# Rows of every weight block laid out in DRAM in turns of 16

## The chip, the cores and the metric

The kernel runs as one launch on all 8 cores of a Trainium2 chip. Its time is the device time of the slowest core in microseconds; the median of 3 runs of the kernel before is 794.99 us (785.08 to 798.49). The profile shows one further execution, read on core 4, its slowest.

## The reference: what is computed

One inference step of a two-layer trunk, D = 2048, in float32. Four cores work on 128 context tokens (32 rows of output each), four on 256 latent tokens (64 rows each). With `h` the normalised and modulated input of a layer:

```
shift, scale, gate = split(silu(cond) @ ada_w[layer] + ada_b[layer])      # ada_w[layer] is 2048 x 6144
layer 0:  qa, ka, va, qb, kb, vb, z = split(h @ attn_w_in)                # windowed and neighbourhood attention
          x += gate * ((attention * silu(z)) @ attn_w_out)
layer 1:  a, g, z = split(h @ conv_w_in)                                  # 31-tap depthwise conv, layer norm
          x += gate * ((silu(ln(conv(a * sigmoid(g)))) * silu(z)) @ conv_w_out)
y = rms_norm(x) * final_g
```

Every core needs all the weights: with the matrices that make shift, scale and gate 245 MB a core are read, for at most 384 token rows. The kernel is a stream of weights past few tokens.

## The kernel before, in words

**Blocks.** All matrices reach a core in blocks of 128 rows x 2048 float32, 1 MB each, into the ring `raw` (`w_raw` in the profile), which has `RAW` = 7 slots of 128 partitions x 8 KB (line 53). There are three kinds: 32 blocks `m` (`mods`: the first layer's shift and scale columns), 64 blocks `a` (`ada_w`: the other modulation columns), 132 blocks `w` (`weights`). `mods` and `weights` are arrays of blocks on the host (`units_of` and the lines in `kernel`), so that a block is 1 MB in one piece; a block `a` is a window of the original matrix, rows of 8 KB that lie 24 KB apart. `PLAN` (lines 63 and 64) is a string of 228 letters, the order of the loads, written out by hand.

**Who loads.** SP issues every block in `feed` (lines 334 to 357). It walks the plan; from the eighth block on it first waits until TensorE has used what lay in the slot (`vec_used` for `m` and `a`, `w_used` for `w`). The load adds 16 to the slot's semaphore `raw_in`. Between blocks SP issues the smaller loads: parameters, the sequence, the caches, biases, `final_g`, and at the end the stores of `y_out` (line 403), which move 64 partitions of 2 KB in each of four transfers.

**Who uses.** Blocks `m` and `a` go straight to TensorE in `vectors_to` (line 440): four matmuls with 32 columns of the condition vector. Of most blocks `w` ScalarE rounds each half to `w_hi` (line 753), VectorE makes the remainder `w_lo` (line 1014), and TensorE multiplies three times in `unit` (lines 501 to 503). A block of the last layer's columns goes to TensorE as it is, in whole or by half (lines 484 and 491). TensorE's program fixes the order in which slots come free; it follows the plan.

**Around the change.** The change touches the source of the load in `feed` and the host's preparation of the three arrays. Ring, waits, semaphores, plan and all engines' programs are the same before and after.

Of the kernel before, what the change touches and what calls it, by code (L numbers as in the profile page):

```python
# [24 lines left out]
P = 128  # L25
D = 2048
# [21 lines left out]
N = 512  # L48
FOLD = D // 2
UNIT_KT = 4  # L50
# [14 lines left out]
A_SCALE1, A_END = KT, 4 * KT  # L65
# [2 lines left out]
VECTORS = GROUPS + 4  # L68
V_GATE0, V_SCALE1, V_SHIFT1, V_GATE1 = range(GROUPS, VECTORS)
REP = 32  # L70
SIDES = 3


# [45 lines left out]
def ada_of(n):  # L119

    return (0, 2, n) if n < A_SCALE1 else (1, (1, 0, 2)[n // KT - 1], n % KT)


def hybrid_trunk(nc, x_seq, cache_k, cache_v, params, consts, mods, ada_w, ada_b, weights, sinks, rpb_rows,
                 ln_g, ln_b, dw_b, final_g, y_out, k_new, v_new):
    ctx = ExitStack()
    with ctx:
# [35 lines left out]
        gate_bias = sb("gate_bias", [P, N])  # L163
        cs_cols = sb("cond_cols", [P, KT, REP])
        row_of = sb("row_of", [P, 4, P])
# [55 lines left out]
        acc = ctx.enter_context(nc.psum_tensor("acc", [P, 4, N], F32))  # L221
        side = ctx.enter_context(nc.psum_tensor("side", [P, SIDES, N], F32))
        vec_acc = ctx.enter_context(nc.psum_tensor("vec_acc", [P, N], F32))
# [64 lines left out]
        def wait_side(e, name, i):  # L288

            e.wait_ge(side_ready, USE[name, i] + 1)  # L290
            return side[:, USE[name, i] % SIDES]

# [36 lines left out]
        @block.sync  # L329
        def _(sp):  # L330
            at = {"m": 0, "w": 0, "a": 0}
            by_slot = []

            def feed(w_end):

                while len(by_slot) < len(PLAN) and (at["w"] < w_end or PLAN[len(by_slot)] != "w"):
                    i = len(by_slot)
                    kind = PLAN[i]
                    if i >= RAW:
                        old, n = by_slot[i - RAW]  # L340
                        if old == "m":
                            sp.wait_ge(vec_used, n + 1)
                        elif old == "a":
                            sp.wait_ge(vec_used, M_PER * GROUPS + n + 1)
                        else:
                            sp.wait_ge(w_used, half_used(2 * n + 1))
                    n = at[kind]
                    if kind == "m":
                        src = mods[n]
                    elif kind == "a":  # L350
                        layer, part, t = ada_of(n)
                        src = ada_w[layer, t * P:(t + 1) * P, part * D:(part + 1) * D]
                    else:
                        src = weights[n]
                    sp.dma_start(raw[:, i % RAW], src).then_inc(raw_in[i % RAW], 16)
                    by_slot.append((kind, n))
                    at[kind] += 1

            sp.dma_start(par[:], params).then_inc(par_in, 16)
            sp.dma_start(const[:], consts).then_inc(const_in, 16)  # L360
            for t in range(2):
                sp.dma_start(xs[:, t], x_seq[t * P:(t + 1) * P]).then_inc(xs_in[t], 16)
            sp.dma_start(sink[:, 0:A_HEADS], sinks.broadcast_to([P, A_HEADS])).then_inc(sink_in, 16)
            sp.dma_start(ck[:], cache_k).then_inc(ck_in, 16)
            feed(14)
            bias_rows = ada_b[:, 2 * D:3 * D].rearrange("l (j n) -> l j n", j=4)
            sp.wait_ge(zeroed, 1)
            sp.dma_start(gate_bias[0:P:REP], bias_rows[0]).then_inc(gb_in, 16)

            sp.wait_ge(h_ready, KT)  # L370
            sp.wait_ge(own_ready, KT)
            sp.dma_start(v[:, 2], cache_v).then_inc(cv_in, 16)
            feed(U_Z + RAW + 2)

            chunk_done(sp, C_Z - 1)
            first = rpb_rows[0:1]
            for row, col, p0, n in ((3, GRID_W - 1, 0, GRID_W), (2, SIDE - 1, GRID_W, SIDE),
                                    (4, GRID_W - 1, GRID_W + SIDE, SIDE)):
                off = row * RPB_W + NB_KW - 1 - col
                src = bass.AP(first.tensor, off, [[1, n], [RPB_ROWS * RPB_W, B_HEADS], [1, RPB_SPAN]])  # L380
                sp.dma_start(rpb[p0:p0 + n], src).then_inc(rpb_in, 16)
            feed(FIRST_HEAD + SCALE1_AT + 2)
            sp.wait_ge(vec_ready, V_GATE0 + 1)
            sp.dma_start(gate_bias[0:P:REP], bias_rows[1]).then_inc(gb_in, 16)

            sp.wait_ge(w_used, half_used(2 * U_O - 1))
            sp.dma_start(ln_rows[0:1, 0], ln_g).then_inc(lng_in, 16)
            sp.dma_start(ln_rows[0:1, 1], ln_b).then_inc(lnb_in, 16)
            feed(U_GLU)
            sp.wait_ge(x_done, 4)  # L390
            for h in range(2):
                row = (gate, z_gate)[h]
                sp.dma_start(row[0:1, FOLD:D], dw_b[:, h * FOLD:(h + 1) * FOLD]).then_inc(dwb_in, 16)
                src = final_g[:, h * FOLD:(h + 1) * FOLD]
                sp.dma_start(fing[h * OUT:(h + 1) * OUT], src.broadcast_to([OUT, FOLD])).then_inc(fg_in, 16)
            feed(U_GLU + 5)
            sp.wait_ge(side_ready, USE["x1", 3] + 1)
            sp.dma_start(x[OUT:P, 0:FOLD], x[0:OUT, FOLD:D]).then_inc(x_moved, 16)
            feed(W_UNITS)
            for i in range(2):  # L400
                sp.wait_ge((fin_dve, fin_act)[i], 1)
                for h in range(2):
                    sp.dma_start(y_out[:, h * FOLD + i * N:h * FOLD + (i + 1) * N],
                                 conv[h * OUT:(h + 1) * OUT, i * N:(i + 1) * N]).then_inc(y_sent, 16)
            sp.wait_ge(y_sent, 16 * 4)
            sp.wait_ge(kn_sent, 16 * 3)
            sp.wait_ge(v_sent, 16)
# [3 lines left out]
        def _(pe):  # L411
# [13 lines left out]
            def vectors_to(u):  # L425

                while done[0] < blocks_before(u):
# [10 lines left out]
                    for j in range(4):  # L438
                        t = 2 * (b - start) + j // 2 if kind == "m" else b - start
                        end = pe.matmul(vec_acc[REP * j:REP * (j + 1)], cs_cols[:, t], raw[:, i % RAW, j * N:(j + 1) * N],  # L440
                                        start=(b == start), stop=(b == vector_end(q) - 1))
# [555 lines left out]
        def _(dve):  # L997
# [54 lines left out]
            dve.drain()  # L1052
            dve.tensor_copy(cs_cols[:], cs[:].unsqueeze(2).broadcast_to([P, KT, REP]))
            dve.drain().then_inc(cs_ready, 1)
# [3 lines left out]
            for j in range(4):  # L1058
                row = slice(REP * j, REP * j + 1)
                dve.memset(row_of[row, j], 1.0)  # L1060
# [299 lines left out]
def constants(core):  # L1360

    ctx_core = core < CTX_CORES
    length = CTX if ctx_core else LAT
    own = own_tokens(core)
    inside = (own >= 0) & (own < length)
    out = np.zeros((P, K_END), np.float32)
    out[:, K_ID:K_ID + P] = np.eye(P, dtype=np.float32)
    for p0, n in ((0, GRID_W), (GRID_W, SIDE), (GRID_W + SIDE, SIDE)):
        out[p0 + np.arange(n), K_FLIP + p0 + n - 1 - np.arange(n)] = 1.0
    out[np.arange(P), K_VALID + np.arange(P)] = np.where(inside, 0.5, 0.0)  # L1370
    keys = np.arange(SEQ)
    mask = np.zeros((2, P, KEYS), np.float32)
    if ctx_core:
        mask[:, :, CTX:] = NEG
    else:
        mask[0, :, 0:SEQ] = np.where(np.abs(own[:, None] - keys[None]) <= 128, 0.0, NEG)
        first = np.clip(own % GRID_W - NB_KW // 2, 0, GRID_W - NB_KW)[:, None]
        col = keys[None] % GRID_W
        mask[1, :, 0:SEQ] = np.where((col >= first) & (col < first + NB_KW), 0.0, NEG)
    mask[:, ~inside] = 0.0  # L1380
    out[:, K_MASK:K_MASK + KEYS], out[:, K_MASK + KEYS:K_MASK + 2 * KEYS] = mask

    q4 = P // 4
    inv = np.float32(10000.0) ** (-np.arange(q4, dtype=np.float32) / np.float32(q4))
    for t, tokens in enumerate((own, np.arange(P), P + np.arange(P))):
        row = (tokens // GRID_W).astype(np.float32)[:, None] * inv[None]
        col = (tokens % GRID_W).astype(np.float32)[:, None] * inv[None]
        angle = np.concatenate([row, col], axis=1)
        if ctx_core:
            angle = np.zeros_like(angle)  # L1390
        out[:, K_COS + t * ANGLES:K_COS + (t + 1) * ANGLES] = np.cos(angle)
        out[:, K_SIN + t * ANGLES:K_SIN + (t + 1) * ANGLES] = np.sin(angle)

    place = (own - out_start(core)) % CTX if ctx_core else own
    for row in np.flatnonzero(inside):
        out[place[row] % P, K_PICK + place[row] // P * P + row] = 1.0
    return out
# [6 lines left out]
    return tiles.transpose(order).reshape(-1, P, UNIT_KT * N)  # L1404


def by_feature(a):

    return a.reshape(-1, P).T
# [65 lines left out]
```

## Time and profile before

| | us |
|---|---|
| median of 3 runs (lowest, highest) | 794.99 (785.08, 798.49) |
| profiled execution | 790.63 |
| its span (core 4, the slowest of 8) | 788.5 |
| spans of the other cores | 773.2 to 784.0 |

Time and span differ by 2.1 us: the span runs from the first to the last instruction of one core. The page of the profile gives each engine's busy time, 40 slices of the span (busy share in tenths, DMA share, GB/s), the queues, the chain of work that ended last, and groups of instructions by line. A mean over the span hides stages, so stretches are asked for by themselves; "DMA share" there is the mean busy share of the core's 16 DMA engines, which can come out a little above 1 in a short stretch.

### The profile page before, as it was taken

What the parts mean: (1) busy time and instruction counts of PE and PEld (TensorE: products, weight loads), DVE (VectorE), ACT (ScalarE), POOL (GpSimd) and SP (SyncE); (2) the same over time, 40 slices, a digit from 0 to 9 for tenths busy, and PEclk for the clock granted to TensorE, in tenths of its full rate; (3) what the DMA queues carried; (4) which work ended last, traced back from release to release, by engine and by line L of the source; (5) the groups of instructions that cost most, each with busy time, mean ns of one, the idle gap of its engine ahead of it and who ended that gap; (6) DMA issues with size and microseconds to landing.
All of it is one profiled execution on the core that took longest, in us unless ns stands there. A gap on an engine that the chain in (4) does not pass through costs nothing.

```text
span 788.5 us, 8369 instructions; the slowest of 8 cores (773.2 to 788.5 us)
## 1 busy us (share of the span) xinstructions
PE 661.3 (84%) x3226; PEld 414.6 (53%) x3226; DVE 361.6 (46%) x519; ACT 270.5 (34%) x413; POOL 15.0 (2%) x24
## 2 busy tenths in 40 slices
PE   2778597799999997888879798869898989896975
PEld 1535255376666775555456565635454545464532
DVE  1003404443242865656535453744426776866302
ACT  3513303333342855534534334522333223112201
POOL 0001001000000000000000000000000000000001
PEclk9988586699999999988979999986898989897998
DMA  9879999999999999999989999999899998888995
GB/s 265 311 251 337 345 319 332 328 301 322 337 338 339 264 331 338 348 314 309 339 278 284 316 320 325 344 332 339 287 333 345 300 324 263 284 277 326 330 338 197
DMA packets 35726, 246.57 MB, mean 313 GB/s; under 512 B 4124, under 2 KB 5180, under 8 KB 6246
## 3 DMA queue, kind: packets, MB, share of 16 engines
q1 hardware_dynamic: 35496, 245.73, 93.4%
q8 instruction: 25, 0.41, 0.2%
q10 hardware_dynamic: 192, 0.33, 0.1%
q14 instruction: 13, 0.11, 0.0%
HBM read 244.92 MB, written 0.85 MB: 312 GB/s over the span
## 4 chain that ended last, share of the span: by engine, by line
PE 55%; DMA 27%; DVE 8%; ACT 4%; ACTq 2%; DVEq 2%; issue 1%; SPq 0%
DMA w_raw<-in_weights 20%; PE acc L501 11%; PE acc L502 9%; PE acc L503 9%; PE vec_acc L440 7%; PE acc L491 6%; PE acc L484 3%; DMA w_raw<-in_mods 3%; DVE w_lo L1014 2%; ACTq L869 2%; ACT w_hi L753 2%; DVE work L1266 2%; DVE conv_t L1268 2%; DMA x_seq<-in_x_seq 2%; PE side L548 2%; DMA w_raw<-in_ada_w 1%
## 5 line engine op out<-in xcount | busy, mean ns | idle before, releaser
L1014 DVE TENSOR_TENSOR w_lo<-w_raw,w_hi 128x1024 fp32r<-128x1024 f32 x168 | 199.2, 1228 | 119.9 <-ACT w_hi L753 115.8
L753 ACT ACTIVATE w_hi<-w_raw 128x1024 fp32r<-128x1024 f32 x168 | 169.1, 1050 | 204.3 <-DMA w_raw<-in_weights 200.3
L440 PE MATMUL vec_acc<-w_raw,cond_cols 128*32 128x512 f32 x768 | 101.2, 636 | 15.1 <-DMA w_raw<-in_mods 8.6
L501 PE MATMUL acc<-w_hi,h_hi 128*128 128x512 f32 x192 | 92.8, 483 | 24.0 <-DVE w_lo L1014 23.9
L501 PE MATMUL acc<-w_hi,seq_hi 128*128 128x512 f32 x160 | 68.9, 431 | 19.8 <-DVE w_lo L1014 19.8
L503 PE MATMUL acc<-w_hi,h_lo 128*128 128x512 f32 x192 | 81.1, 422 | 0.0
L502 PE MATMUL acc<-w_lo,h_hi 128*128 128x512 f32 x192 | 80.7, 420 | 0.0
L501 PEld LDWEIGHTS acc<-w_hi,h_hi 128*128 128x128 f32 x192 | 39.6, 206 | 60.6 <-DVE w_lo L1014 34.2
L491 PE MATMUL acc<-w_raw,h 128*128 128x512 f32 x128 | 68.8, 665 | 0.0
L502 PE MATMUL acc<-w_lo,seq_hi 128*128 128x512 f32 x160 | 66.9, 418 | 0.0
L503 PE MATMUL acc<-w_hi,seq_lo 128*128 128x512 f32 x160 | 66.4, 415 | 0.0
L440 PEld LDWEIGHTS vec_acc<-w_raw,cond_cols 128*32 128x32 f32 x768 | 19.4, 112 | 66.6 <-issue 44.5
L501 PEld LDWEIGHTS acc<-w_hi,seq_hi 128*128 128x128 f32 x160 | 32.5, 203 | 37.7 <-DVE w_lo L1014 21.9
L1266 DVE TENSOR_TENSOR work<-u_t,params 128x1984 f32<-128x1984 f32 x16 | 35.6, 2226 | 22.7 <-ACTq L934 21.7
L502 PEld LDWEIGHTS acc<-w_lo,h_hi 128*128 128x128 f32 x192 | 39.8, 208 | 10.1 <-issue 3.9
L503 PEld LDWEIGHTS acc<-w_hi,h_lo 128*128 128x128 f32 x192 | 39.5, 206 | 9.3
L491 PEld LDWEIGHTS acc<-w_raw,h 128*128 128x128 f32 x128 | 27.4, 214 | 21.7 <-issue 18.5
L484 PE MATMUL acc<-w_raw,y_t 128*64 128x256 f32 x256 | 30.7, 384 | 7.8 <-DMA w_raw<-in_weights 7.8
L785 ACT ACTIVATE seq_hi<-x_t 128x256 fp32r<-128x256 f32 x16 | 6.3, 417 | 89.1 <-DVE x_t L1101 89.1
L503 PEld LDWEIGHTS acc<-w_hi,seq_lo 128*128 128x128 f32 x160 | 32.4, 203 | 8.0
L502 PEld LDWEIGHTS acc<-w_lo,seq_hi 128*128 128x128 f32 x160 | 32.5, 203 | 7.2
L1268 DVE TENSOR_REDUCE conv_t<-work 128x64 f32<-128x1984 f32 x16 | 35.5, 2220 | 1.2
(169 smaller groups left out, 628.5 us busy)
## 6 DMA issues: line engine op xcount, KB each, us to landing
w_raw<-in_weights SPq DMA_DIRECT2D x132, 1024.0 KB, 10.8
w_raw<-in_ada_w SPq DMA_DIRECT2D x64, 1024.0 KB, 10.9
w_raw<-in_mods SPq DMA_DIRECT2D x32, 1024.0 KB, 19.1
x_seq<-in_x_seq SPq DMA_DIRECT2D x2, 1024.0 KB, 11.8
consts<-in_consts SPq DMA_DIRECT2D x1, 896.0 KB, 7.6
cache_k_rows<-in_cache_k SPq DMA_DIRECT2D x1, 640.0 KB, 14.5
v<-in_cache_v SPq DMA_DIRECT2D x1, 640.0 KB, 10.8
final_g<-in_final_g SPq DMA_DIRECT2D x2, 256.0 KB, 10.3
```

Source lines behind the costliest of these rows:

```text
L440: end = pe.matmul(vec_acc[REP * j:REP * (j + 1)], cs_cols[:, t], raw[:, i % RAW, j * N:(j + 1) * N], start=(b == start), stop=(b == vector ...
L484: end = pe.matmul(acc_of(c)[0][rows, col:col + N // 2], tokens, half_of(raw, W_LOADS[u], n)[:, piece], start=(kt == 0), stop=(kt == KT - 1))
L491: end = pe.matmul(out, h1[:, kt], half_of(raw, W_LOADS[u], n)[:, cols], start=(kt == 0), stop=(kt == KT - 1))
L501: pe.matmul(out, xh, wh, start=(kt == 0), stop=False)
L502: pe.matmul(out, xh, wl, start=False, stop=False)
L503: end = pe.matmul(out, xl, wh, start=False, stop=(kt == KT - 1))
L548: end = pe.matmul(bank[:, t * P:(t + 1) * P], rows[:, f * P:(f + 1) * P], diag[:, t], start=True, stop=True)
L753: act.activation(w_hi[:, hi_slot(n)], half_of(raw, i, n), ACT.Copy).then_inc(hi_ready, 1)
L869: act.drain().then_inc(pt_ready, 1)
L1014: dve.tensor_tensor(half_of(w_lo, i, n), half_of(raw, i, n), w_hi[:, hi_slot(n)].bitcast(F32), ALU.subtract).then_inc(lo_ready, 1)
L1266: dve.tensor_tensor(products, moved, taps.unsqueeze(1).broadcast_to([P, OUT, TAPS]), ALU.mult)
L1268: dve.tensor_reduce(convT[:, f], products, mybir.AxisListType.X, ALU.add)
```

## The change

On the host each block's 128 rows are put in another order before the arrays are handed over: `turns_of` views a block as 16 groups of 8 rows and stores it as 8 turns of 16 rows, turn r holding row r of every group. Logical row 8e + r thus lies at place 16r + e. The blocks `a` are cut out of `ada_w` on the host too, so that all three arrays are lists of blocks of 1 MB, shaped 8 x 16 x 2048. In the kernel the load takes the block with its first two dimensions swapped, a source of 16 x 8 x 2048 whose outer step is 8 KB and whose middle step is 128 KB. The destination stays 128 partitions x 8 KB, and each partition gets the row that it had before. The reordering on the host is not in the time.

```diff
--- before.py
+++ after.py
@@ -68,6 +68,7 @@
 VECTORS = GROUPS + 4
 V_GATE0, V_SCALE1, V_SHIFT1, V_GATE1 = range(GROUPS, VECTORS)
 REP = 32
+QUEUES = 16
 SIDES = 3
 
 
@@ -345,13 +346,7 @@
                         else:
                             sp.wait_ge(w_used, half_used(2 * n + 1))
                     n = at[kind]
-                    if kind == "m":
-                        src = mods[n]
-                    elif kind == "a":
-                        layer, part, t = ada_of(n)
-                        src = ada_w[layer, t * P:(t + 1) * P, part * D:(part + 1) * D]
-                    else:
-                        src = weights[n]
+                    src = {"m": mods, "a": ada_w, "w": weights}[kind][n].rearrange("r e c -> e r c")
                     sp.dma_start(raw[:, i % RAW], src).then_inc(raw_in[i % RAW], 16)
                     by_slot.append((kind, n))
                     at[kind] += 1
@@ -1404,6 +1399,12 @@
     return tiles.transpose(order).reshape(-1, P, UNIT_KT * N)
 
 
+def turns_of(blocks):
+
+    parts = blocks.reshape(-1, QUEUES, P // QUEUES, UNIT_KT * N)
+    return np.ascontiguousarray(parts.transpose(0, 2, 1, 3))
+
+
 def by_feature(a):
 
     return a.reshape(-1, P).T
@@ -1439,6 +1440,13 @@
     cache_k = np.ascontiguousarray(np.concatenate([cache_a_k[0, 0], cache_b_k[0, 0]], axis=1).reshape(P, KV_W))
     cache_v = np.ascontiguousarray(np.concatenate([cache_a_v[0, 0], cache_b_v[0, 0]], axis=1).reshape(P, KV_W))
 
+    weights, mods = turns_of(weights), turns_of(mods)
+    ada_rows = []
+    for n in range(A_END):
+        layer, part, t = ada_of(n)
+        ada_rows.append(ada_w[layer, t * P:(t + 1) * P, part * D:(part + 1) * D])
+    ada_rows = turns_of(np.stack(ada_rows))
+
     maps = []
     for core in range(CORES):
         ctx_core = core < CTX_CORES
@@ -1454,7 +1462,7 @@
             rows = b_rpb[0][:, top:top + RPB_ROWS]
         maps.append({
             "x_seq": x_seq, "cache_k": cache_k, "cache_v": cache_v, "params": np.ascontiguousarray(params),
-            "consts": constants(core), "mods": mods, "ada_w": ada_w, "ada_b": ada_b, "weights": weights, "sinks": a_sink,
+            "consts": constants(core), "mods": mods, "ada_w": ada_rows, "ada_b": ada_b, "weights": weights, "sinks": a_sink,
             "rpb_rows": np.ascontiguousarray(rows).reshape(-1), "ln_g": conv_ln_g, "ln_b": conv_ln_b, "dw_b": conv_dw_b,
             "final_g": final_g.reshape(1, D)})
```

## Rows read from the trace of the kernel before

**Rows 1.** Spans and granted TensorE clock: slowest core, then the two dies.

```profile
core 4: 788.5 us, clock 0.889
...
die 0 (median of its cores): 781.1 us, clock 0.910
die 1 (median of its cores): 782.8 us, clock 0.906
```

**Rows 2.** Page, engines and 40 slices: busy share, DMA, GB/s.

```profile
PE 661.3 (84%) x3226; PEld 414.6 (53%) x3226; DVE 361.6 (46%) x519; ACT 270.5 (34%) x413; POOL 15.0 (2%) x24
...
PE   2778597799999997888879798869898989896975
...
DMA  9879999999999999999989999999899998888995
GB/s 265 311 251 337 345 319 332 328 301 322 337 338 339 264 331 338 348 314 309 339 278 284 316 320 325 344 332 339 287 333 345 300 324 263 284 277 326 330 338 197
```

**Rows 3.** Page, queues: packets by size; queue, packets, MB, share of 16 engines.

```profile
DMA packets 35726, 246.57 MB, mean 313 GB/s; under 512 B 4124, under 2 KB 5180, under 8 KB 6246
...
q1 hardware_dynamic: 35496, 245.73, 93.4%
```

**Rows 4.** Page, chain of work that ended last: by engine, by line.

```profile
PE 55%; DMA 27%; DVE 8%; ACT 4%; ACTq 2%; DVEq 2%; issue 1%; SPq 0%
DMA w_raw<-in_weights 20%; PE acc L501 11%; PE acc L502 9%; PE acc L503 9%; PE vec_acc L440 7%; PE acc L491 6%; PE acc L484 3%; DMA w_raw<-in_mods 3%; DVE w_lo L1014 2%; ACTq L869 2%; ACT w_hi L753 2%; DVE work L1266 2%; DVE conv_t L1268 2%; DMA x_seq<-in_x_seq 2%; PE side L548 2%; DMA w_raw<-in_ada_w 1%
```

**Rows 5.** Waits of ScalarE: engine, tile, line, releaser: us, times, longest.

```profile
ACT w_hi L753 <- DMA w_raw<-in_weights: 200.3, 65, 8.7
```

**Rows 6.** SP: waits for slots; then issues, ns min/median/max.

```profile
SPq L355 <- PE acc L503: 323.4, 68, 14.8
SPq L355 <- PE vec_acc L440: 139.9, 90, 31.2
SPq L355 <- PE acc L491: 125.9, 32, 9.3
SPq L355 <- PE acc L484: 58.8, 25, 12.9
...
L355 SPq DMA_DIRECT2D w_raw<-in_weights x132: 327/328/1985, 45.6 to 760.9; - x132
```

**Rows 7.** Page, DMA issues: count, KB each, median us from issue to landing.

```profile
w_raw<-in_weights SPq DMA_DIRECT2D x132, 1024.0 KB, 10.8
w_raw<-in_ada_w SPq DMA_DIRECT2D x64, 1024.0 KB, 10.9
```

**Rows 8.** Stretches: all loads, mostly m, a and w, mostly w. Last: DMA, GB/s.

```profile
30.00:778.00 748.00, 648.92 (x3187) 408.50 (x3188) 356.01 (x488) 257.14 (x393) 13.34 (x18) 0.89 0.95 317
58.00:143.00 85.00, 64.94 (x312) 39.62 (x316) 26.22 (x47) 18.52 (x36) 8.90 (x12) 0.74 0.99 331
306.00:452.00 146.00, 121.97 (x587) 79.52 (x586) 75.47 (x170) 67.11 (x117) 0.00 (x0) 0.90 0.96 314
660.00:776.00 116.00, 98.53 (x631) 58.59 (x631) 54.45 (x44) 18.55 (x34) 0.84 (x2) 0.91 0.92 318
```

**Rows 9.** Stretch of 6 us with the highest rate, same columns.

```profile
770.00:776.00 6.00, 4.57 (x38) 2.60 (x40) 1.70 (x4) 0.61 (x3) 0.84 (x2) 1.00 1.01 426
```

**Rows 10.** Stretch of 1 us with stores of y_out alone; those stores.

```profile
786.00:787.00 1.00, 0.00 (x0) 0.00 (x0) 0.00 (x0) 0.00 (x0) 0.00 (x0) 0.50 0.91 209
...
L403 SPq DMA_DIRECT2D y_out<-conv x4: 547/594/605, 783.8 to 785.7; - x4
...
y_out<-conv SPq DMA_DIRECT2D x4, 128.0 KB, 2.4
```

**Rows 11.** DMA and GB/s in 40 slices of 306 to 452 us.

```profile
DMA  9999999999999998999999999999386999999969
GB/s 343 352 341 355 343 355 325 348 350 278 267 314 346 350 350 319 274 274 308 339 334 332 370 316 343 330 357 323 132 236 153 278 305 316 339 339 346 377 218 299
```

## The prediction

> **What bounds the kernel now.** I read the views in this order: engines and slices, queues, chain of waits, waits, then stretches of the loads. The span of the slowest core is 788.5 us, its two dies lie within 1.7 us of each other, so no core is disturbed [rows 1]. TensorE is busy 84% of it, but the DMA tells more: in nearly every slice the 16 DMA engines are 90% busy or more, while GB/s wanders from 264 to 348 at the same busy share [rows 2]. The queue of SP holds 93.4% of sixteen engines' span, and 35,726 less 6,246 = 29,480 packets are whole rows of 8 KB [rows 3]; 228 blocks of 128 rows are 29,184 of them. The chain of waits has 27% DMA, of it 24% loads into w_raw, and most of the rest is TensorE working off what has landed [rows 4]. ScalarE, first to touch a block, waits 200.3 us for weights [rows 5]. So the kernel is bound by the stream of blocks, with TensorE not far behind: 661.3 us over 228 blocks is 2.9 us a block, and at 317 GB/s a block of 1.05 MB takes 3.3 [rows 8]. SP on its side waits for free slots, 323.4 us and more, so loads go out as soon as a slot is free and about three blocks stand in the queue (10.8 us from issue to landing over 3.3) [rows 6, 7].
>
> **What the change does, part by part.** Bytes, number of loads, destination, ring of seven slots, semaphores and every consumer stay. Three things change.
>
> (1) Issue. The load has one more dimension. An issue now takes 327 ns [rows 6]; 228 of them are 75 us of an SP that waits over 600 us for slots. Its cost is between nothing and some tens of ns each, covered by that wait; I take 0. Were the cover gone, 50 ns each would be 11 us.
>
> (2) Where rows lie in DRAM. Rows that one block reads are now next to each other, 8 KB apart, in turns of 16; before, neighbouring partitions were 8 KB apart for mods and weights and 24 KB apart for ada_w. This case has a comparison of spacings. Per busy engine: mods mostly, 331/(16 x 0.99) = 20.9 GB/s; a stretch with more ada_w than weights, 314/(16 x 0.96) = 20.4; weights almost alone, 318/(16 x 0.92) = 21.6 [rows 8]. Three times the spacing moved the rate by 2 to 6%, less than stretches of one kind differ. No row shows sixteen engines on neighbouring rows, so the bounds are: nothing lost; or gained, the stalls above the clean rate. The clean rate is 426/(16 x 1.01) = 26.4 GB/s [rows 9], or 8192 B in 0.310 us; the mean is 245.73 MB over 0.934 x 788.5 = 736.5 us, 333.7 GB/s, 20.9 an engine, 0.393 us a row. I take the nearest rows, the spacings: 0.
>
> (3) Which partitions an engine writes, and when. This is where I choose. Before, source and destination both are 128 rows and can be dealt out alike. Now the source's outer dimension is 16, each index holding eight rows that go to eight neighbouring partitions. [...] The trace shows what such sharing costs: when 16 engines serve 64 partitions only, in the stores of y_out at the very end, with nothing else in the queue, they are 91% busy and move 209 GB/s, 14.4 GB/s each, against 26.4 for a clean stretch over 128 partitions [rows 9, 10]. A row of 8 KB at 14.4 is 0.571 us. That they are stores, of 2 KB rows, makes this an upper end; the lower end is no sharing at all, 0 extra.
>
> The mechanism of the forecast: half of the partitions carry about half the rate, so a way into SBUF belongs to some partitions and bears little more than one engine. [...] The queue holds three blocks and packets differ, so engines run apart, but little: I take six rows of ten. A met row costs 0.571 us; the others lie between 0.310 and 0.393, and since the total demand falls I take the middle, 0.345. The mean is 0.6 x 0.571 + 0.4 x 0.345 = 0.481 us. The trace names no engine for a packet, so no row shows the old or the new split.
>
> [...]
>
> **The sum.** 228 x 8 = 1,824 rows an engine. Before 1,824 x 0.393 = 717 us, so 736.5 - 717 = 19.5 us are other transfers, unchanged. After 1,824 x 0.481 = 877 us. The DMA engines idle 788.5 - 736.5 = 52 us now: start, tail, and moments when the ring is full. The last kind goes, since a block would take 3.85 us against TensorE's 2.9; I keep 28 of the 52. Span 877 + 19.5 + 28 = 925 us. What lies around it is 790.63 - 788.5 = 2 us: 927, and I say 925. The profiled execution stands 0.5% below the median of 794.99, within the spread of the three runs. Nothing hides the extra: every engine downstream waits for blocks. Bounds: half of the rows met and the others clean, 0.441 us, 854 us; all met, 0.571 us, 1,091 us.
>
> **Rivals.**
> [...]
> - *No change.* The split doesn't alter, or the engines' buffers hide the sharing, and spacing in DRAM does nothing, as the stretches say [rows 8]. Time 791 us. It decides if the packets of blocks keep their 0.39 us. Against it: the store burst.
> - *Faster.* Sixteen engines reading 128 KB in one piece stall less in DRAM. Of 0.393 us, 0.083 are stalls above clean. The best slices within a stretch of loads hold 352 to 355 GB/s at full busy share [rows 11], 0.369 us a row; that much kept up saves 1,824 x 0.024 = 44 us, of which TensorE, idle only 16% of the span, lets about 36 through: 755 us. [...]
>
> **How the numbers follow.** Chances: forecast 0.69, always in step 0.08, no change 0.11, faster 0.12. The case for the forecast is the size of the store burst's loss; what holds it back is that the split is read from the shape of the source and not from the trace. The range, 785 to 1,070 us, takes in the forecast's bounds nearly whole and reaches down to no change; it leaves out the faster case and most of the in-step case. The forecast's own range is 850 to 1,060. About 2% is what a measurement of this kernel can tell from no change: slower by over 2% 0.77, within 2% 0.11, faster 0.12.
>
> **What would show it.** Right, if (a) the median time from issue to landing of blocks rises from 10.8 us to 12 or more, (b) the DMA stays at 0.97 or more in the slices at 260 to 300 GB/s in place of 317, (c) GB/s per busy engine falls to 16 to 18.5, never near 26, (d) ScalarE's wait for weights rises by 50 us or more and TensorE's busy share falls to about 72%, (e) the issue at SP stays near 327 ns, (f) transfers whose order isn't changed (x_seq, y_out) keep their times. Wrong in step 3, if a stretch of 5 us still runs at 26 GB/s an engine; wrong in step 2, if the rate of a busy engine rises above 21.6. [...]

## The result and the profile after

The changed kernel takes 1,050.20 us (median of 4 runs, 1,042.19 to 1,061.04) against 796.74 us before, measured again beside it. The ratio is 1.335, with a 95% interval of 1.327 to 1.343: a third slower. It is taken from the fast executions alone and so is not the quotient of these two medians, 1.318. The profiled execution, 1,061.04 us, is the slowest of the four.

The page of the changed kernel: the span, the engines, DMA and GB/s in 40 slices, the queue of SP, the chain by engine (they answer to rows 2, 3 and 4).

```profile
span 1059.2 us, 8369 instructions; the slowest of 8 cores (982.4 to 1059.2 us)
PE 719.3 (68%) x3226; PEld 435.1 (41%) x3226; DVE 361.7 (34%) x519; ACT 271.0 (26%) x413; POOL 14.2 (1%) x24
...
DMA  9999999999999999999999999999999999999995
GB/s 249 243 228 228 227 225 227 227 228 232 224 236 245 239 239 243 243 248 246 230 228 228 226 229 233 240 277 277 242 222 222 209 227 228 230 229 235 248 254 124
...
q1 hardware_dynamic: 35496, 245.73, 99.5%
...
DMA 60%; PE 27%; DVE 4%; ACT 3%; ACTq 2%; issue 1%; DVEq 1%; SPq 0%
```

Packets and bytes of SP's queue are those of before to the last digit (35,496; 245.73 MB), and so is the number of instructions. Only the rate fell: SP's queue keeps the 16 engines busy for 99.5% of the span in place of 93.4%, at 209 to 277 GB/s in all slices but the last, where the kernel before had 251 to 348. The chain is now 60% DMA.

Next the longest wait of ScalarE, the issues of blocks at SP, the time to landing, and one row of stretch (DMA share and GB/s last), in answer to rows 5 to 8.

```profile
ACT w_hi L748 <- DMA w_raw<-in_weights: 418.9, 88, 20.2
...
L350 SPq DMA_DIRECT2D w_raw<-in_weights x132: 536/537/8925, 47.3 to 1021.4; - x132
...
w_raw<-in_weights SPq DMA_DIRECT2D x132, 1024.0 KB, 24.8
...
y_out<-conv SPq DMA_DIRECT2D x4, 128.0 KB, 2.4
...
30.00:1018.00 988.00, 688.08 (x3074) 420.06 (x3074) 354.35 (x485) 256.66 (x389) 11.14 (x16) 0.82 1.01 235
```

A busy engine moves 235/(16 x 1.01) = 14.5 GB/s, against 20.9 before. That is the rate of the store burst of before, 14.4 [rows 10], now for the whole kernel. That the two agree so closely is in part chance: the 14.5 is a mean over faster and slower stretches, as shown below.

### The profile page after: what moved, and what is told of

It reads as the page before. It is cut to its first block, busy times and chain, and to the rows that moved or that the text cites. A ratio compares the mean times of both kernels' runs of the same rounds, so it can differ in the third digit from the quotient of the medians.

```text
span 1059.2 us, 8369 instructions; the slowest of 8 cores (982.4 to 1059.2 us)
## 1 busy us (share of the span) xinstructions
PE 719.3 (68%) x3226; PEld 435.1 (41%) x3226; DVE 361.7 (34%) x519; ACT 271.0 (26%) x413; POOL 14.2 (1%) x24
## 3 DMA queue, kind: packets, MB, share of 16 engines
q1 hardware_dynamic: 35496, 245.73, 99.5%
## 4 chain that ended last, share of the span: by engine, by line
DMA 60%; PE 27%; DVE 4%; ACT 3%; ACTq 2%; issue 1%; DVEq 1%; SPq 0%
DMA w_raw<-in_weights 49%; DMA w_raw<-in_mods 8%; PE acc L496 5%; PE acc L497 4%; PE acc L498 4%; PE vec_acc L435 3%; PE acc L486 3%; DVE w_lo L1009 2%; DMA w_raw<-in_ada_w 2%; ACT w_hi L748 2%; ACTq L864 2%; PE acc L479 2%; DMA x_seq<-in_x_seq 1%; PE side L623 1%; PE side L543 1%
## 5 line engine op out<-in xcount | busy, mean ns | idle before, releaser
L496 PE MATMUL acc<-w_hi,h_hi 128*128 128x512 f32 x192 | 96.2, 501 | 98.4 <-DVE w_lo L1009 96.5
L435 PE MATMUL vec_acc<-w_raw,cond_cols 128*32 128x512 f32 x768 | 114.9, 696 | 58.4 <-DMA w_raw<-in_mods 45.5
L496 PE MATMUL acc<-w_hi,seq_hi 128*128 128x512 f32 x160 | 72.2, 451 | 42.7 <-DVE w_lo L1009 34.5
L497 PE MATMUL acc<-w_lo,h_hi 128*128 128x512 f32 x192 | 84.8, 442 | 0.0
L498 PE MATMUL acc<-w_hi,h_lo 128*128 128x512 f32 x192 | 84.6, 440 | 0.0
L479 PE MATMUL acc<-w_raw,y_t 128*64 128x256 f32 x256 | 37.9, 446 | 25.2 <-DMA w_raw<-in_weights 19.5
L623 PE MATMUL side<-v,probs_t 128*128 128x128 f32 x96 | 20.0, 363 | 51.4 <-ACTq L864 51.4
L479 PE MATMUL acc<-w_raw,h 128*64 128x256 f32 x256 | 36.1, 436 | 15.8 <-DMA w_raw<-in_weights 15.8
L623 PEld LDWEIGHTS side<-v,probs_t 128*128 128x128 f32 x96 | 17.0, 258 | 57.1 <-issue 56.5
L496 PE MATMUL acc<-w_hi,y_hi 128*128 128x512 f32 x64 | 31.4, 491 | 12.3 <-DVE w_lo L1009 12.3
## 6 DMA issues: line engine op xcount, KB each, us to landing
w_raw<-in_weights SPq DMA_DIRECT2D x132, 1024.0 KB, 24.8
x_seq<-in_x_seq SPq DMA_DIRECT2D x2, 1024.0 KB, 11.8
final_g<-in_final_g SPq DMA_DIRECT2D x2, 256.0 KB, 18.5
```

The source lines that it names most:

```text
L479: end = pe.matmul(acc_of(c)[0][rows, col:col + N // 2], tokens, half_of(raw, W_LOADS[u], n)[:, piece], start=(kt == 0), stop=(kt == KT - 1))
L496: pe.matmul(out, xh, wh, start=(kt == 0), stop=False)
L497: pe.matmul(out, xh, wl, start=False, stop=False)
L498: end = pe.matmul(out, xl, wh, start=False, stop=(kt == KT - 1))
L623: end = pe.matmul(bank[:, 0:P], pT[:, h % 2, i * P:(i + 1) * P], v[:, i, kv * P:(kv + 1) * P], start=(i == 0), stop=(i == 2))
```

## Experiments

Theory 1 is the prediction's: with the split into 16 groups of 8, engines meet in pairs on a way into SBUF (a way is the author's word for a path that serves only some of its partitions). Ways, pairs, and which rows an engine takes are its assumptions: no trace names an engine for a packet, so the runs test them by time and rate alone. Theory 2: engines that read neighbouring rows of DRAM at one time slow one another. Theory 3: a third dimension makes a load dearer. All times are medians; ratios are to the kernel before, timed beside each.

**Natural order, same split.** Rows keep their natural order in DRAM; a ninth row behind each group of eight only keeps the dimensions apart, so that groups begin 72 KB apart.

```diff
-    return np.ascontiguousarray(parts.transpose(0, 2, 1, 3))
+    return np.ascontiguousarray(np.concatenate([parts, parts[:, :, 0:1]], axis=2))
-    src = {...}[kind][n].rearrange("r e c -> e r c")
+    src = {...}[kind][n][:, 0:P // QUEUES]
```

> [...] Theory 1, pairs of engines share a way into SBUF because of the split into 16 groups: as slow as the changed kernel, 1,030 to 1,070 us. Theory 2, sixteen engines on neighbouring rows of DRAM slow one another: back to 785 to 800 us. Theory 3, a third dimension makes each load dearer whatever its sizes: also 1,030 to 1,070 us.

Measured: 1,047.21 us, ratio 1.318 (1.311 to 1.325). With the order in DRAM put back, all of the loss stays: the time is 3 us below the changed kernel's 1,050.20. Theory 2 falls.

**Turns of 32.** The order by turns stays; one constant changes, so that the source is 32 x 4 x 2048.

```diff
-QUEUES = 16
+QUEUES = 32
```

> The order in DRAM is by turns again, but of 32 groups of 4 rows: the source is 32 x 4 x 2048, four turns of 32 neighbouring rows. [...] Theory 2: still slow, 950 us or more, since rows that are read at one time are still neighbours. Theory 3: still 1,030 to 1,070 us.

Measured: 799.58 us, ratio 1.009 (1.005 to 1.013). All but 1% of the loss is gone, with three dimensions and with 32 neighbouring rows of DRAM in each turn. Theory 1 allows this if pairs don't meet with groups of four, which is again its assumption. The issue at SP, and the stretch of all loads:

```profile
L350 SPq DMA_DIRECT2D w_raw<-in_weights x132: 534/535/3327, 46.4 to 769.6; - x132
...
30.00:780.00 750.00, 628.65 (x3140) 398.33 (x3142) 353.56 (x484) 255.84 (x389) 11.65 (x16) 0.91 0.95 314
```

The issue is as long as in the changed kernel (535 ns against 327 before) and costs nothing that can be seen; Theory 3 falls. What the DRAM order does by itself is at most the 1%: a small loss, no gain.

**Two loads of 64 partitions.** Back to the arrays, order and two-dimensional source of the kernel before; each block goes as two loads, of the lower and upper 64 partitions or, in the control, of the even and the odd ones. The three waits on `raw_in` count 32 a block.

```diff
-    sp.dma_start(raw[:, i % RAW], src).then_inc(raw_in[i % RAW], 16)
+    for h in range(2):     # control: raw[h:P:2, i % RAW], src[h:P:2]
+        sp.dma_start(raw[h * OUT:(h + 1) * OUT, i % RAW], src[h * OUT:(h + 1) * OUT]).then_inc(raw_in[i % RAW], 16)
```

> The kernel before, its arrays in its order, with each block loaded by two loads of 64 neighbouring partitions (0 to 63, 64 to 127) in place of one of 128. Theory 1: sixteen engines work on 64 partitions at a time, as in the stores of y_out, so most rows are met: 8 x 0.571 to 8 x 0.614 us a block, 1,040 to 1,150 us, less where engines run far enough apart that some are in one half and some in the other. Theories 2 and 3: DRAM order and dimensions are those of before, so 790 us, plus at most 1 or 2% for twice as many loads.

> As the run with halves, again two loads of 64 partitions for a block, but of the even and of the odd partitions, so that each load spans all 128. This is the control for the number and size of loads. Theory 1: no pair of engines shares a way, 785 to 805 us. If loads of 64 partitions are slow whatever the partitions, it is as slow as the halves.

Measured: halves 1,070.49 us, ratio 1.350 (1.343 to 1.357); even and odd 796.19 us, ratio 1.003 (0.999 to 1.007). The stretch of all loads, the halves and then the control, one fence each:

```profile
30.00:1030.00 1000.00, 689.14 (x3106) 417.98 (x3106) 354.51 (x486) 255.99 (x389) 11.07 (x16) 0.83 1.01 234
```

```profile
30.00:775.00 745.00, 633.64 (x3154) 400.29 (x3154) 354.15 (x486) 255.92 (x389) 11.87 (x16) 0.91 0.95 317
```

Number and size of the loads are the same. Only which partitions go together differs, and with them which rows of DRAM, whose order did not matter in the two runs above; it makes 234 or 317 GB/s. The whole loss can thus be had with the arrays and the two dimensions of before. The price is one of partitions. Of the three theories only Theory 1 allows that; its pairs and ways stay an assumption.

**Why the loss is so large.** That leaves the size. The trace of the changed kernel holds a hint that the rows before don't. Core 0, a stretch before and one behind a moment in which the queue runs empty (DMA share and GB/s last), and then the 40 slices of 1.25 us from 690 to 740 us.

```profile
690.00:704.00 14.00, 12.71 (x54) 8.04 (x50) 6.20 (x12) 4.35 (x6) 0.00 (x0) 0.73 1.02 359
720.00:740.00 20.00, 18.21 (x68) 9.55 (x66) 3.68 (x3) 3.17 (x3) 0.00 (x0) 1.00 1.02 222
...
DMA  9999999999999999999631999999999999999999
GB/s 380 387 367 360 347 367 347 367 367 374 308 265 229 282 292 380 360 315 315 262 125 52 242 256 223 210 262 210 242 210 216 210 210 210 249 236 216 236 210 210
```

This core had reached 359 GB/s with the very same loads, 22.0 GB/s an engine. SP issued only three blocks between 686 and 716 us: it waited 13.3 us for TensorE in front of another transfer, and then for free slots. The queue ran dry (the digits 6, 3, 1), and behind it the rate was 222.

It is no single case. Core 6 of the same execution, before, in and behind its dry spell of 477 to 480 us, and once more later:

```profile
400.00:470.00 70.00, 53.80 (x227) 36.40 (x226) 39.83 (x64) 32.97 (x39) 0.00 (x0) 0.95 1.02 309
477.00:480.00 3.00, 3.00 (x9) 1.97 (x8) 2.92 (x12) 2.00 (x2) 0.00 (x0) 0.51 0.53 150
485.00:535.00 50.00, 34.00 (x172) 21.50 (x170) 19.30 (x43) 14.82 (x30) 0.00 (x0) 0.89 1.02 226
700.00:770.00 70.00, 60.20 (x218) 33.26 (x218) 25.37 (x35) 21.56 (x25) 0.00 (x0) 0.89 1.02 321
```

From 50 to 100 us this core ran at 218 GB/s, and from 784 to 834 us, behind its next dry spell, at 222. So the rate climbs for 200 us and more and then falls back at once. Cores 2, 3 and 4 do the same: 331 GB/s from 420 to 440 us and 220 from 460 to 480 on core 2, 317 (760 to 780 us) and 232 (800 to 820) on core 3, 311 (460 to 480 us) and 220 (480 to 500) on core 4. The cores' spans, 982.4 to 1,059.2 us, lie further apart than before. Two explanations follow, neither of which a trace shows by itself. Theory 4: an empty queue puts the engines in step, partners then meet at every row, and they drift apart slowly. Theory 5: they meet nearly always, whatever happens in the queue. To tell them apart, three kernels, timed on one chip, have 18 forced dry spells each, by the same wait.

```diff
+    if i and i % 12 == 0:
+        sp.wait_ge(raw_in[(i - 1) % RAW], 16 * ((i - 1) // RAW + 1))
```

> The changed kernel, but ahead of every twelfth block SP waits until the block before it has landed, so that the queue is dry 18 times. Theory 4, an empty queue puts the 16 engines in step, and only noise draws partners apart afterwards: nearly all rows are met, 8 x 0.59 to 8 x 0.61 us a block, and with 2 to 3 us for each dry spell 1,110 to 1,170 us. Theory 5, partners meet at nine rows of ten whatever happens in the queue (they draw each other into step, or share something all the time): the dry spells cost only themselves, 1,085 to 1,110 us.

> The same 18 waits in the kernel before, the control for what a dry spell costs by itself. Both theories: 2 to 3 us each where the loads bound the time, 820 to 845 us.

Measured: the split with dry spells 1,188.05 us (1,186.88 to 1,189.71); the kernel before with the same waits 824.37 us, against 801.89 for before itself on that chip. By themselves the 18 dry spells cost 22 us; with the split the time is 138 us above the 1,050 of the other chip, on which the kernel before is only 5 us faster (796.74 us). The 116 us between speak for Theory 4; the time is somewhat above what it expected (1,110 to 1,170 us). The changed kernel with dry spells, core 0, a stretch with no dry spell in it:

```profile
320.00:370.00 50.00, 35.25 (x151) 23.29 (x149) 13.11 (x12) 13.76 (x16) 0.00 (x0) 0.90 1.01 222
```

222/(16 x 1.01) = 13.7 GB/s, 0.596 us for a row of 8 KB: by Theory 4 this is the price of a row that is met throughout, nearly twice the clean 0.310 [rows 9].

The third kernel adds a skew behind each dry spell: a block in three loads, of the first 4, the next 12 and the last 16 of its 32 groups of four rows. This was meant to set the engines of a pair four rows, half of a load, apart. All other blocks are loaded as in the changed kernel. The blocks for it are prepared on the host, and the waits count 48 for them.

```diff
+    if i % 12 == 0:        # next run: i % 12 == 1
+        for a, b in ((0, 4), (4, 16), (16, 32)):
+            sp.dma_start(raw[4 * a:4 * b, i % RAW], skewed[i // 12, a:b, 0:4])\
+                .then_inc(raw_in[i % RAW], 16)
+    else:
         sp.dma_start(raw[:, i % RAW], src).then_inc(raw_in[i % RAW], 16)
```

> [...] Theory 4: pairs start each stretch half a load apart and do not meet; GB/s after a dry spell is 300 or more and the time 850 to 950 us. Theory 5: no better than without the skew, 1,085 us or more. If it is the number of engines on neighbouring partitions and not their timing that costs, also no better.

Measured: 1,147.99 us, 40 us less than without the skew and far above the 850 to 950 expected. Its trace suggests why. SP's three loads, and a stretch of core 0 behind them:

```profile
307.40 2.19 SPq L359 DMA_DIRECT2D w_raw<-in_skewed  x3
...
320.00:345.00 25.00, 23.91 (x100) 16.67 (x101) 8.50 (x8) 7.21 (x9) 0.00 (x0) 0.84 1.02 262
```

Three issues take 2.19 us, 0.73 each, on an empty queue; four clean rows take 1.24 (0.310 each [rows 9]). By this reckoning more than half of the intended lag, 0.73 of 1.24 us, was gone before it began; that is an estimate, as the trace shows no lag. 262 GB/s is 262/(16 x 1.02) = 16.1 an engine, 0.510 us a row: between in step and clean. The next run moves the skew by one block, so that the three loads wait in a filled queue. In its trace (core 5) the issue of a whole block ends at 308.41 us and that of the three loads behind it at 310.60 us; eight rows at the clean 0.310 us last until 308.41 + 2.48 = 310.89 us, so by this estimate all three are queued in time.

> As the run with dry spells and skewed blocks, but the skewed block is the second behind each dry spell, not the first. [...] Behind a whole block the three loads are all queued before an engine reaches them, so that the lag is the full four rows. Theory 4 (what counts is how far apart partners are): far fewer rows are met, 0.35 to 0.45 us a row, 300 GB/s or more behind each dry spell, and 870 to 980 us. If partners are drawn together whatever they start with, no better than 1,148 us.

Measured: 980.36 us, ratio 1.245 (1.240 to 1.250), at the upper edge of what was expected: 208 us less than with dry spells alone, though on another chip, on which the kernel before takes 787.05 us in place of 801.89. It is also less than the changed kernel's 1,050, which has no forced dry spells. Core 5, 40 slices of 1 us from 330 to 370 us; one dry spell ends at 309 us, the next shows in the digits 3, 1, 0, 0, 4:

```profile
DMA  9999999899999999999999998631004797999998
GB/s 164 148 155 196 199 213 160 209 295 344 320 360 344 336 352 344 369 377 369 352 360 385 377 393 328 262 156 49 25 0 41 90 328 180 279 197 262 205 303 147
```

From 339 to 354 us the engines do 320 to 393 GB/s, more than the 317 of the kernel before, with the split that otherwise gives 222. Up to 338 us the queue also holds some 960 small packets of another transfer (`rpb`), which take time and move little. From 363 us, behind the dry spell, the rate is down again, at 147 to 303 GB/s: one whole block goes ahead of the skewed one. So the split alone doesn't slow the loads. That the timing of the engines to one another decides, and that it is partners meeting, is inferred, as the trace names no engine.

**One skew at the start**, and no dry spell added: two small loads into a spare tile ahead of the first block, of 4 and then of 12 groups of 8 rows of 4 KB, meant to set partners half a load apart once. SP also waits, behind the second block, until these two have landed.

```diff
+    ...
+    for n in (4, 12):
+        src = rows[0:8 * n].rearrange("(r n) c -> n r c", n=n)
+        sp.dma_start(spare[0:8 * n] if n == 12 else spare[96:128], src).then_inc(skewed, 16)
+    feed(2)
+    sp.wait_ge(skewed, 32)
```

> [...] Theory 4: the first stretch of blocks, from about 30 us to the first dry queue, runs at 300 GB/s or more where the changed kernel has 225 to 245; behind the first dry queue it is as without them, so the time is only 0 to 4% shorter, 1,005 to 1,050 us. If partners are drawn together within a few blocks: 225 to 245 GB/s from the start and no gain.

Measured: 1,049.21 us, ratio 1.332 (1.328 to 1.337), no gain overall. From 22 to 40 us the cores run at 234, 240, 260, 299, 254, 317, 239 and 243 GB/s, against 229, 236, 227, 239, 221, 232, 215 and 256 in the changed kernel: the skew took on two cores clearly (299 and 317); 260 and 254 are no more than the 256 that one core has without it. Core 5 before, in and behind its first dry spell:

```profile
22.00:41.00 19.00, 13.74 (x91) 11.82 (x90) 1.02 (x5) 11.06 (x20) 0.00 (x0) 0.91 1.01 318
44.00:46.00 2.00, 2.00 (x25) 0.55 (x20) 0.00 (x0) 0.00 (x0) 0.00 (x0) 1.00 0.66 74
50.00:90.00 40.00, 23.20 (x104) 13.44 (x104) 8.79 (x16) 6.29 (x12) 2.74 (x4) 0.74 1.02 222
```

Where it took, the first empty queue ended it, 318 GB/s before and 222 behind; on core 3 likewise, 299 and then 225 from 50 to 90 us. Why it failed on six cores is open: the parameters and the sequence are loaded ahead of it and may have set the engines apart already. As both theories allow a time near 1,050, only these two cores speak for Theory 4.

**Is there anything in the place of rows?** The kernel before with 256 B of padding behind each row of mods and weights.

```diff
+    return np.ascontiguousarray(np.pad(blocks, ((0, 0), (0, 0), (0, PAD))))    # PAD = 64 floats
```

> The kernel before, with 256 B of padding behind each row of mods and weights in DRAM, so rows of 8 KB lie 8,448 B apart (ada_w keeps its 24 KB). It asks whether the place of rows in DRAM is worth anything at all, in either direction. If DRAM order does nothing, as the stretches of before and the run with 32 groups of 4 suggest: within 1% of before, 786 to 802 us. If stalls come from rows that fall on the same part of DRAM because their distance is a power of two: 740 to 775 us.

Measured: 800.59 us against 801.89 us: nothing. Cores 4 to 7, whose granted clock is 0.90 to 0.93 in both kernels, have a median span of 777 us with the padding and without it. With the turns of 32 that is the second order of rows that moves the time by 1% or less.

## Why the prediction was right and wrong

- **Step 1, issue:** said 327 ns at SP would grow by some tens of ns at most and cost nothing. The issue rose by 210 ns to 537, 48 us over 228 loads, which is four times the bound given; that bound was the author's estimate, which no row shows. The cost was nothing that can be told from the 1% of the run with 32 groups.
- **Step 2, place in DRAM:** taken at 0. Measured 1% slower by turns of 32 rows, and with 16 groups the turns take 1,050.20 us where natural order takes 1,047.21; right within what mattered.
- **Step 3, the split:** that the split costs, through the partitions, was right: natural order is as slow (1,047.21 us), 32 groups of 4 come back to 799.58 us, and loads of 64 partitions run at 234 GB/s as halves and at 317 as even and odd ones. The skewed run (980.36 us against 1,188.05) points to engines that have to meet for it. Which partitions an engine writes in any of these kernels, and that two engines share a way, is the author's assumption; no trace names an engine. That a way bears little more than one engine was an estimate from the store burst [rows 9, 10].
- **The term that failed: the share of rows met, 0.6.** No row or run shows it; it was the author's estimate. The runs put it higher. By the queue's own share, 0.995 x 1,059.2 = 1,054 us of busy time, less the 19.5 us of other transfers, over 1,824 rows is 0.567 us a row where the sum had 0.481. With 0.596 as the price of a met row, as Theory 4 reads the 222 GB/s, and the 0.345 assumed for the others, the share is (0.567 - 0.345)/(0.596 - 0.345) = 0.88. That is the slowest core; for the fastest, core 5, 0.999 x 982.4 us gives 0.527 us and 0.73 in the same way, still above 0.6. The price itself was nearly right (0.571). The 0.345 was called the middle of 0.310 and 0.393, which is 0.352; that is worth 5 us. "The queue holds three blocks and packets differ, so engines run apart" was too weak an argument: on core 6 the rate takes 200 us and more to climb, from 226 GB/s (485 to 535 us) to 321 (700 to 770 us), and behind the next dry spell it is 222. That this is engines drifting apart and falling back into step is Theory 4's reading.
- **The sum:** 1,824 x (0.567 - 0.481) = +157 us; idle time of the DMA engines, 5 us in place of the 28 kept, -23 us; 925 + 157 - 23 = 1,059, the span measured. The bound with every row met, 1,091 us, to which the prediction gave 0.08 as "always in step", lay nearer (1,050) than the forecast. The median stayed inside the range of 785 to 1,070 only because the range reached most of the way to that bound; that is no merit of the forecast, whose rise of 130 us came out as 254.
- **What was to be seen:** landing rose to 24.8 us (asked: 12 or more), DMA share stayed full, ScalarE's wait rose by 219 us, the stores kept their 2.4 us from issue to landing and x_seq its 11.8: right. GB/s of 260 to 300 and 16 to 18.5 an engine: wrong, 235 and 14.5. The issue near 327 ns: wrong, 537. TensorE at about 72%: 68%.
- **Rivals of no change (791 us) and faster (755 us):** for the first the packets of blocks had to keep their 0.39 us, and they took 0.567. The faster one needed a gain from neighbouring rows, of which no run shows any: with turns of 32 the time is 799.58 us, 1% above before, and with 16 groups the turns take 3 us more than natural order. What it calls "stalls above clean" was also measured with less company than the rest: in the 6 us of rows 9, when core 4 moved 426 GB/s, core 5 moved none and core 7 moved 1 GB/s, so several cores had finished loading. While all cores were loading, the best stretches shown here are at 359 GB/s (core 0 of the changed kernel, 690 to 704 us). Single slices of 4 us in rows 11 reach 370 and 377.

## What to carry to other kernels

Look at how a load's source is divided into groups, and at which partitions go together in one load, before reordering anything in DRAM. Here a source with an outer dimension of 16 groups of 8 rows made the kernel a third slower, 32 groups of 4 cost 1%, and two loads of 64 neighbouring partitions a block cost 35% where even and odd ones cost nothing that can be measured. When a forecast rests on engines that meet at random, don't take the random share for granted: here the share worked out afterwards was 0.73 to 0.88 where 0.6 was assumed. Ask what could put them in step, and size the worst case as a likely one.

## What the runs showed of the hardware that was not expected

- A row of 8 KB takes 0.310 us clean (measured while core 5 loaded nothing, 0 GB/s) and 0.596 us behind an empty queue with the split into 16 groups. The same loads run at 359 or 222 GB/s, and on core 0 of the changed kernel a dry spell within 16 us lies between the two (690 to 704 us, 720 to 740 us). That it is the engines' relative timing which changes is inferred: a skew between them brings the rate back (980.36 us where 1,188.05 was measured without it).
- The fast stretches did not last: after 311 to 359 GB/s the queue of cores 0, 2, 3, 4 and 6 of the changed kernel ran dry or nearly so, and behind it the rate was 220 to 232. On core 0 SP was waiting for TensorE before it ran dry: 13.3 us, and then up to 7.9 us for a free slot. On core 6 the climb from 226 to 321 GB/s takes over 200 us. Core 5 fell from 347 GB/s (350 to 390 us) to 227 (410 to 450 us) at a mere dip of the DMA share, to 6 tenths for half a microsecond, so the queue need not run wholly dry. Why the climb is so slow is open.
- The load of a block with a three-dimensional source took SP 535 to 537 ns to issue, that of the kernel before, with two dimensions, 327 to 328. The two-dimensional loads of 64 partitions took 580 to 582 ns, halves and even and odd ones alike (medians).
